# Three of the last four V tiles and the last two key norms moved into the attention of the second mixer

### Which function is being tuned?

```python
proj = h @ w_in                       # q, k, v: 1024 columns each, and an index part
q = rope(rms_norm_2(q, q_gain), positions)
k = rope(rms_norm_2(k, k_gain), positions)
...
_, idx = lax.top_k(score, topk)       # which keys a query may see
s = einsum('bqhd,bqkhd->bqhk', q, k[idx]) * HEAD_DIM_2 ** -0.5
p = softmax(where(valid, s, NEG))
o = einsum('bqhk,bqkhd->bqhd', p, v[idx])
return o @ w_out
```

### Which lines change?

V tiles 1 to 3 of the last four are no longer made ahead of the attention: their 24 matmuls (each 128 x 256) go one by one between the score matmuls and the transposes of steps 1 to 8, 10 to 17 and 19 to 26 of the attention, into PSUM bank 7, and ScalarE copies each tile at the end of the step of its last matmul. All pairs' outputs now use bank 6, and the copy of a pair must be done before the next pair writes it. TensorE waits for the key norms pair by pair. The norms of key tiles 14 and 15 are done by VectorE at its steps 3 and 7 of the attention. The attention's outputs are written to `qk2` (over the queries) rather than to `hT`, which the V matmuls still read, and the output projection reads them there.

```diff
--- before.py
+++ after.py
@@ -1551,6 +1551,8 @@
         V_HALVES = [1, 0, 1, 1, 0, 1, 1, 0] + [1, 2] * 4 + [1, 0, 1, 1, 0, 1, 1, 0]
         V_DONE = [(2 + sum(V_HALVES[:y + 1])) // 2 for y in range(len(LOGITS))]
         assert V_DONE[-1] == 12
+
+        FILLERS = [*range(1, 9), *range(10, 18), *range(19, 27)]
         rbuf = (acc, rs)
 
         evac2 = sem("proj2_evacuated")
@@ -1688,14 +1690,25 @@
                         pe.wait_ge(s_hroot, v - 1)
                     pe.matmul(ps[:, 4 + v % 2, :], C("head_ones"), sq[:, v % 2, :], start=True, stop=True)\
                         .then_inc(s_ss, 1)
-            for i in range(1, NB):
-                last_values(i)
-
-            pe.wait_ge(s_hn, 32)
-            pe.wait_ge(evac2, C2_V3 + 4)
+            def filler(st):
+
+                if st not in FILLERS:
+                    return
+                n = FILLERS.index(st)
+                i, c = 1 + n // KC, n % KC
+                if c == 0:
+                    pe.wait_ge(evac2, C2_V3 + i)
+                mm = pe.matmul(ps[:, 7, 0:256], hT[:, c, i * P:(i + 1) * P], wtile(n2 + 14, c, KC, 0, 256),
+                               start=(c == 0), stop=(c == KC - 1))
+                if c == KC - 1:
+                    mm.then_inc(tile_done, 1)
+
+            pe.wait_ge(evac2, C2_V3 + 1)
             for st in range(NU2 + 3):
                 if st < NU2:
                     u, (pair, i) = st, UNITS2[st]
+                    if i == 0:
+                        pe.wait_ge(s_hn, 2 * (9 + pair))
                     if u >= 2:
                         pe.wait_ge(s_mask2, 3 * (u - 2) + 2)
                     for s in range(2):
@@ -1703,6 +1716,7 @@
                                        head2(0, 2 * pair + s)[:, i * P:(i + 1) * P],
                                        head2(8, 2 * pair + s)[:, 0:(i + 1) * P], start=True, stop=True)
                     mm.then_inc(s_qk2, 1)
+                filler(st)
                 if 2 <= st < NU2 + 2:
                     u, (pair, i) = st - 2, UNITS2[st - 2]
                     pe.wait_ge(s_norm2, 2 * u + 2)
@@ -1718,12 +1732,14 @@
                     u, (pair, i) = st - 3, UNITS2[st - 3]
                     pe.wait_ge(s_tca, u + 1)
                     pe.wait_ge(s_tcd, u + 1)
-                    if pair >= 2:
-                        pe.wait_ge(s_o2, pair - 1)
+                    if pair >= 1:
+                        pe.wait_ge(s_o2, pair)
+                    if pair == 6:
+                        pe.wait_ge(evac2, C2_V3 + 4)
                     for j in range(i + 1):
                         for s in range(2):
                             h = 2 * pair + s
-                            mm = pe.matmul(ps[s * HD:(s + 1) * HD, 6 + pair % 2, i * P:(i + 1) * P],
+                            mm = pe.matmul(ps[s * HD:(s + 1) * HD, 6, i * P:(i + 1) * P],
                                            v2[:, j, h * HD:(h + 1) * HD], pt2[u % 2][:, s, j * P:(j + 1) * P],
                                            start=(j == 0), stop=(j == i))
                     mm.then_inc(s_pv2, 1)
@@ -1732,7 +1748,7 @@
                     slot_wait(pe, n2 + 15 + m // 2)
                 if m >= 4:
                     pe.wait_ge(x_ready, 5 * KC + m - 3)
-                gemm(ps[:, m % 4, :], n2 + 15 + m // 2, m % 2, lambda c: hT[:, c, :],
+                gemm(ps[:, m % 4, :], n2 + 15 + m // 2, m % 2, lambda c: qk2[:, c, :],
                      first=(lambda c: pe.wait_ge(s_o2, c + 1)) if m == 0 else None)
 
         def mix2_act(act):
@@ -1781,9 +1797,12 @@
                     act.activation(sq[:, t % 2, :], ps[:, t % 4, :], ACT.Square).then_inc(evac2, 1)
                     act.activation(act_t[:, t % 2, :], ps[:, t % 4, :], ACT.Copy).then_inc(evac2, 1)
                     swap_halves_act(act, act_t[:, 2 + t % 2, :], ps[:, t % 4, :], s_hswap)
-            for i in range(NB):
+            def last_v_copy(i):
+
                 act.wait_ge(tile_done, e2 + E2_V3 + i + 1)
-                act.activation(v2[:, i, 3 * 256:], ps[:, i, 0:256], ACT.Copy).then_inc(evac2, 1)
+                act.activation(v2[:, i, 3 * 256:], ps[:, 7 if i else 0, 0:256], ACT.Copy).then_inc(evac2, 1)
+
+            last_v_copy(0)
             for st in range(NU2 + 3):
                 if 2 <= st < NU2 + 2:
                     u, (pair, i) = st - 2, UNITS2[st - 2]
@@ -1804,7 +1823,9 @@
                 if st >= 3 and UNITS2[st - 3][1] == NB - 1:
                     pair = UNITS2[st - 3][0]
                     act.wait_ge(s_pv2, st - 2)
-                    act.activation(hT[:, pair, :], ps[:, 6 + pair % 2, :], ACT.Copy).then_inc(s_o2, 1)
+                    act.activation(qk2[:, pair, :], ps[:, 6, :], ACT.Copy).then_inc(s_o2, 1)
+                if st in FILLERS[KC - 1::KC]:
+                    last_v_copy(1 + FILLERS.index(st) // KC)
 
         def mix2_dve(dve):
             dve.wait_ge(s_sin, 3)
@@ -1867,6 +1888,14 @@
             for n in range(ROUNDS):
                 top_round(1, n)
             choose(1)
+            def head_norm(v):
+
+                dve.wait_ge(s_hroot, v + 1)
+                dve.reciprocal(rbuf[v % 2][:, :], rbuf[v % 2][:, :]).then_inc(s_hn, 1)
+                dve.wait_ge(s_hn, 2 * v + 1)
+                dve.wait_ge(s_hrope, 3 * v + 3)
+                dve.tensor_tensor(qk2[:, v, :], qk2[:, v, :], rbuf[v % 2][:, :], ALU.mult).then_inc(s_hn, 1)
+
             dve.wait_ge(s_gained, 4)
             for t in range(17):
                 if t < 16:
@@ -1877,16 +1906,13 @@
                     dve.tensor_tensor(act_t[:, 2 + t % 2, :], act_t[:, 2 + t % 2, :], sin, ALU.mult).then_inc(s_hrope, 1)
                     dve.wait_ge(s_hrope, 3 * t + 2)
                     dve.tensor_tensor(qk2[:, t, :], qk2[:, t, :], act_t[:, 2 + t % 2, :], ALU.add).then_inc(s_hrope, 1)
-                if t >= 1:
-                    v = t - 1
-                    dve.wait_ge(s_hroot, v + 1)
-                    dve.reciprocal(rbuf[v % 2][:, :], rbuf[v % 2][:, :]).then_inc(s_hn, 1)
-                    dve.wait_ge(s_hn, 2 * v + 1)
-                    dve.wait_ge(s_hrope, 3 * v + 3)
-                    dve.tensor_tensor(qk2[:, v, :], qk2[:, v, :], rbuf[v % 2][:, :], ALU.mult).then_inc(s_hn, 1)
+                if 1 <= t <= 14:
+                    head_norm(t - 1)
             dve.wait_ge(s_bias, 3)
 
             for st in range(NU2 + 2):
+                if st in (3, 7):
+                    head_norm(14 if st == 3 else 15)
                 if 1 <= st <= NU2:
                     u = st - 1
                     o = 2 * (u % 3)
```

### What does the profiler show before the change?

One profiled execution on the slowest core, in us unless ns is written; L12 is line 12 of the kernel. 1 busy time (PEld: TensorE's weight loads), 2 busy tenths in 40 slices (PEclk: granted clock), 3 DMA queues, 4 the chain that ended last, 5 costly groups with the idle time before them and its releaser, 6 DMA issues. The chain is left out here.

```text
span 2802.5 us, 29209 instructions
## 1 busy us (share of the span) xinstructions
PE 2686.7 (96%) x11452; PEld 1966.3 (70%) x11452; DVE 1348.4 (48%) x2184; ACT 569.6 (20%) x1054; POOL 836.2 (30%) x694
## 2 busy tenths in 40 slices
PE   8999999999999999999999889999997589999999
PEld 7888885655545888887654546888644544888888
DVE  5544313146533554524498634555562942666521
ACT  2000002211201000002335532222203410222200
POOL 5444430000213544341000223443020822344432
PEclk9999999999999999999999999999998799999999
DMA  7455322211113555422122002223323212122221
GB/s 232 160 172 167 119 83 85 76 50 60 45 60 101 177 171 170 133 85 89 46 61 74 31 16 75 91 83 98 111 49 88 74 60 86 65 91 90 74 96 57
DMA packets 248404, 262.82 MB, mean 94 GB/s; under 512 B 31864, under 2 KB 232908, under 8 KB 248140
## 3 DMA queue, kind: packets, MB, share of 16 engines
q1 hardware_dynamic: 232620, 206.77, 23.6%
q10 hardware_dynamic: 15648, 54.18, 5.7%
HBM read 253.97 MB, written 6.29 MB: 93 GB/s over the span
## 5 line engine op out<-in xcount | busy, mean ns | idle before, releaser
L614 PE MATMUL ps<-hT,ring 128*128 128x256 f32 x2816 | 656.1, 381 | 2.9 <-ACT hT L1041 1.4
L614 PEld LDWEIGHTS ps<-hT,ring 128*128 128x128 f32 x2816 | 537.5, 191 | 79.2 <-issue 3.4
L614 PE MATMUL ps<-phase,ring 128*128 128x256 f32 x2112 | 498.4, 379 | 0.0
L542 POOL TENSOR_TENSOR ring<-ring 128x512 f32<-128x512 f32 (+1 forms) x124 | 158.7, 1280 | 1019.8 <-DMA ring<-in_ffn_w 519.7
L614 PEld LDWEIGHTS ps<-phase,ring 128*128 128x128 f32 x2112 | 400.5, 190 | 54.0
L670 PE MATMUL ps<-phase,ring 128*128 128x256 f32 x1848 | 400.6, 379 | 1.3 <-issue 1.3
L670 PEld LDWEIGHTS ps<-phase,ring 128*128 128x128 f32 x1848 | 350.7, 190 | 49.1 <-issue 1.7
L1142 PE MATMUL ps<-hT,ring 128*128 128x512 f32 x512 | 227.2, 601 | 3.1 <-ACT phase L1326 2.6
L1606 PE MATMUL ps<-hT,ring 128*128 128x512 f32 x448 | 195.8, 594 | 1.4 <-ACT hT L1041 0.9
L545 POOL TENSOR_TENSOR ring<-ring 128x512 f32<-128x512 f32 (+1 forms) x124 | 189.2, 1526 | 0.0
L696 DVE TENSOR_TENSOR act_t<-u,ps 128x256 f32<-128x256 f32 x176 | 73.3, 420 | 240.5 <-PE ps L614 240.2
(11 more groups left out here) (331 smaller groups left out, 2981.8 us busy)
## 6 DMA issues: line engine op xcount, KB each, us to landing
ring<-in_ffn_w SPq DMA_DIRECT2D x60, 1024.0 KB, 5.3
ring<-in_ffn_w_up SPq DMA_DIRECT2D x44, 1024.0 KB, 5.1
phase<-in_ada_w ACTq DMA_DIRECT2D x64, 512.0 KB, 4.4
ring<-in_w_in SPq DMA_DIRECT2D x19, 1024.0 KB, 5.3
sq<-in_ada_w ACTq DMA_DIRECT2D x32, 512.0 KB, 4.2
ring<-in_attn_w_in SPq DMA_DIRECT2D x14, 1024.0 KB, 5.1
ring<-in_ffn_w_down SPq DMA_DIRECT2D x8, 1408.0 KB, 6.5
ring<-in_ssm_w_glu SPq DMA_DIRECT2D x8, 1024.0 KB, 6.2
```

What stands on the lines that cost most here:

```text
L542: pool.tensor_tensor(s1, a21, a22, ALU.add).then_inc(combined, 1)
L614: mm = pe.matmul(ps[:, 4 * w + bank_of[name], 0:HALF], left[:, c], right[name](c), start=(opens and c == 0), stop=(c == KC // 2 - 1), skip ...
```

### How long did it take before?

| | |
|---|---|
| median of three runs | 2806.56 us (2805.25 to 2806.91) |
| the profiled execution: its time, its span | 2804.32 us, 2802.5 us |
| mean granted TensorE clock | 0.974 |
| busy: TensorE matmuls, VectorE, ScalarE, GpSimd | 96%, 48%, 20%, 30% |
| L1606, matmuls of `gemm` in the second mixer | 195.8 us in 448 instructions |
| slice of lowest TensorE share (of 40) | 5 tenths |

### Did it help?

New time over old: 0.9984, so close to no change.

The changed kernel takes 2800.05 us (median of 20 runs, 2796.11 to 2808.12) against 2805.26 us (20 runs, 2801.69 to 2808.97): ratio 0.9984, 95% interval 0.9977 to 0.9991. By the ratio that is 4.5 us faster, 2.5 to 6.5; the two medians differ by 5.2.

A forecast was written before the change was run, and what follows sets the result against it. TensorE was taken to bound only ahead of the attention; inside, VectorE's masks, ScalarE's exponentials and VectorE's reciprocal in turn. The sum -9.8 + 5.8 + 1.2 = -2.8 us gave 2804 us, range 2799.5 to 2810.

The forecast's parts named there:

- The start: Ahead of the attention: first scores at about 1553.2 in place of 1562.97, 9.8 us earlier.
- The two late norms: In VectorE's attention loop: each norm, 4.0 us less 1.17 us idle, delays it about 2.9 us, 5.8 together.
- The single matmuls: In the attention: 10.5 us mostly fits TensorE's 14 us idle; 0.2 us for each of six pairs, 1.2 us.
- One output bank and three V copies on ScalarE: In the attention: both should hide in ScalarE's idle time, with no cost in the sum.
- The strongest way to slower: TensorE starves in both attention norms, its clock halves behind them: about 10 us back, 2814 us; slower by over 0.2%: 0.12.

### Why was the prediction right, with one term missing and two mis-sized?

The prediction was 2804 us, 2.8 us saved, most likely within 0.2% of before. Its sum had three terms: the start 9.8 us earlier, 5.8 us for two late norms, 1.2 us for the single matmuls. Measured were 2800.05 us and 4.5 us saved (ratio 0.9984, interval 0.9977 to 0.9991), a second time 0.9988 (0.9978 to 0.9997). The main cause: the attention's first scores start 9.9 us earlier, because V tiles 1 to 3 and two key norms no longer stand ahead of them, and the two norms, now inside VectorE's loop, take 7.2 us of that back. A further 2.1 us come from the end of the attention, where TensorE ran at full clock in place of half. The section from V tile 0 to the output projection, in two profiles of each kernel, takes 101.0 and 101.7 us against 106.05 and 106.11.

- The start, 9.8 us earlier. Right: scores begin 5.53 us behind V tile 0, and did 15.40 behind it. It needed both moves: with the norms alone moved they begin 15.30 behind it, and with the V tiles alone moved they begin 5.52 behind it but the next scores wait 7.13 us for the first mask.
- The two late norms, 2.9 us each, 5.8 together, from VectorE's 4.0 us less its 1.17 us of idle. The mechanism was right and the size too small. VectorE itself holds the loop 2.72 and 2.74 us. But against the changed kernel without the two norms, the first two intervals between wide scores (the 64x512 ones, one set in each head pair) are 3.93 and 3.27 us longer, 7.20 together. The rest, 1.7 us, goes mostly through TensorE: it idles 3.75 us in the first stall, then its granted clock is 0.80 over 8.61 us (a mean of its two levels, 2.4 and 1.2 GHz), and VectorE waits for TensorE 1.05 us in the first interval and 0.48 in the second; in the changed kernel without the two norms it doesn't wait for TensorE there at all. With the two norms alone moved, in the kernel before, the same two intervals grew by 6.68 us, the section by 5.74 (its last part was 0.86 shorter at a higher clock) and the whole kernel by 6.2 us (ratio 1.0022, 1.0013 to 1.0030).
- The single matmuls, 1.2 us. Too large. With the late norms left out, the seven intervals between the pairs' wide scores sum to 75.29 us against 75.55 before; leaving 21 of the 24 matmuls out saved 0.3 us. In the last five of them, at full clock in both kernels, the changed kernel takes 51.89 us and the kernel before 51.84. Without late norms the masks follow the exponentials and not TensorE, as the prediction said, and 10.5 us of matmuls went into its idle time.
- One output bank and three V copies on ScalarE, put at nothing. Right: the stretch from the last pair's wide scores to the last transposes takes 6.30 us in both kernels.
- The missing term: the end of the attention. The last transposes and products ran at half clock before (5.08 us, clock 0.50) and at full clock in the changed kernel (2.94 us, clock 1.00), and the whole last part, from the last pair's wide scores to the output projection, repeated to 0.01 us in a second profile of each (11.38 and 11.39, 9.24 and 9.25). That is 2.1 us of the section's gain, for which the prediction had no term. TensorE's idle times ahead of that part are nearly the same in both. The low clock also went on into the output projection, which took 55.66 us before and 55.20 in the changed kernel, 0.46 us more outside the section. That isn't the projection's new input: with only the norms moved it reads the old one, at the end of a shorter low stretch, and takes 55.20 too.
- The strongest way to slower, in which the clock is halved behind both norms and gives back about 10 us. The clock did fall behind both norms, but what they cost beyond VectorE's own 5.46 us is 1.7, not 10, and it rose again within a pair. Such a stretch needs no late norm: in the first interval of the kernel before the clock was at half too (0.50 from 1569.3 to 1576.1).

The terms as measured, 9.86 saved at the start, 7.20 paid for the norms, 0.26 saved in the loop by what else changed, 2.14 saved at the end, make the 5.05 us of the section to rounding. Without the end they come to 2.9 us, next to the 2.8 forecast, but that is luck: the norms cost 1.4 us more and the single matmuls 1.5 us less than forecast. The whole kernel's interval (2.5 to 6.5 us saved) can't tell 2.8 from 5.05.

The two parts of the change aren't equal. With the V tiles moved and all norms left ahead of the attention, the section takes 103.39 us and the kernel 0.9982 of before (0.9973 to 0.9991), which the whole change (0.9984 and 0.9988) doesn't beat, though its section is shorter by 1.7 to 2.4 us. VectorE then makes both norms while TensorE waits 7.13 us for the first mask, which comes 2.4 us earlier than before, about what VectorE idled ahead of it (2.30 us). Up to the last part the section is 92.00 us, against 91.76 and 92.45 in the changed kernel. So to move the norms only moved the same wait; what it seems to bring, 2.1 us (9.24 against 11.39 for the last part), is the clock of the last part.

The Trainium skill, in "TensorE: Matmul & The Clock Gate", Part 1, says that the array's clock is halved after idling and that the phase of the monitor makes the same kernel measure differently from run to run. The first interval agrees (16.84 and 17.48 us in two profiles of the same kernel); the last part did not vary (9.24 and 9.25, 11.38 and 11.39). That does not speak against it: in both profiles of the kernel before the clock first fell 21.7 us behind V tile 0, and in those of the changed kernel its second fall came 32.2 and 32.6 us behind it, so the phase hardly differed between the two profiles of a kernel.

What stays open is why the last part keeps its full clock in the changed kernel alone. All 24 single matmuls without late norms gave 11.39 us, late norms without any single matmul 10.52, with three of them 10.35, both together 9.24 and 9.25. The moment at which the end of the attention meets the clock's own timing is a rival to anything in the kernel's work: the sections differ in length, and no run here moved that end alone. So it is not shown that the norms or the single matmuls keep the clock up, nor that another small change would leave these 2.1 us in place.

### What carries over to other kernels?

Work moved from before a loop into it was free here only on the engine that is off the loop's chain: 10.5 us of TensorE matmuls, put in singly, cost 0.3 us at most, while 8 us of VectorE, in two pieces, cost 7. When two things hold a start, find out what each is worth alone, and count a stall at the engine that idles through it too, since its clock may be lower behind it. When single executions differ by as much as the change is worth, compare the section between two fixed marks, part by part, and look behind the second mark for a clock that has not yet risen again.

### What did the runs show of the hardware?

- A VectorE reciprocal of 128x512 float32 takes 3.34 us where a multiplication of that size takes 0.69.
- The granted clock at the end of the attention differs between kernels with the same last instructions (0.50, 0.61, 0.64 and 1.00 in the last transposes and products), and the time of that part repeats to 0.01 us in a second profile of two of them.
- A clock that falls at the end of the attention stays low into the next stage: the output projection's 128 matmul instructions took 55.66 us behind it and 55.20 where it had not fallen.
- In front of V tile 0, where the code is the same in all kernels, the profiles reach it between 1544.95 and 1551.96 us. Single executions of the same code so differ by up to 7 us in what lies ahead.
